# More weight buffers, an even order of blocks, and an earlier ranking in a mixture-of-experts layer

### What is the reference?

```python
def moe_ffn(h, ...):                       # h: 512 tokens x 1024
    scores = sigmoid(xt @ w_router)        # 64 experts
    # the best 4 of 8 groups, the best 8 experts in them, weights scaled to 2.5
    ...
    for each expert e:                     # its tokens, gathered as rows
        y = (silu(rows @ w_gate[e]) * (rows @ w_up[e])) @ w_down[e]
        out[tok] += y * wr[:, None]
    shared = (silu(xt @ ws_gate) * (xt @ ws_up)) @ ws_down
    return routed + shared
# D_MODEL 1024, EXPERT_FF 256: gate and up are 1 MB each for one expert, down 1 MB
```

### Which lines change?

The kernel has six gate/up and six down buffers; to make room, the attention output and the modulation rows lie in one tensor, and the gains of the last layer norm are loaded at the end of the loop instead of ahead of it. The block table spreads the pairs evenly among the single blocks, with the wide ones in two places. The counting and ranking products run ahead of the shared expert's third gate/up product, and the sorting ahead of the fourth. The stores of the shared expert's rows are issued by ScalarE instead of SyncE. The transposes of the overflow table move from ahead of the loop into its first block.

```diff
@@ block_table
+    singles = plain[:9] + wide[:2] + plain[9:20] + wide[2:] + plain[20:]
     blocks = [((0, 0), (0, 1)), ((1, 0), (1, 1)), ((0, 2), (1, 2))]
-    while pairs or plain:
-        blocks += pairs[:1] + plain[:2]
-        pairs, plain = pairs[1:], plain[2:]
-        if len(pairs) == 7:
-            blocks += wide
-            wide = []
+    placed = 0
+    for i, single in enumerate(singles):
+        while placed < len(pairs) and placed * len(singles) <= i * len(pairs):
+            blocks.append(pairs[placed])
+            placed += 1
+        blocks.append(single)
...
-NGU, NDN = 5, 4
+NGU, NDN = 6, 6
...
-        bc = sb("bc", 4096)
-        att = sb("att", 4352)
+        joint = sb("joint", 4352 + 4096)
+        att, bc = joint[:, 0:4352], joint[:, 4352:8448]
...
-        gu_flat = [ring[:, 8192:12288], ring[:, 12288:16384], ring[:, 16384:20480], ring[:, 4096:8192], xres[:, :]]
+        gu_flat = [ring[:, 8192:12288], ring[:, 12288:16384], ring[:, 16384:20480], ring[:, 4096:8192], joint[:, 1024:5120], xres[:, :]]
-        dn_flat = [ring[:, 0:2048], ring[:, 2048:4096], kq[:, 2048:4096], kq[:, 4096:6144]]
+        dn_flat = [ring[:, 0:2048], ring[:, 2048:4096], kq[:, 2048:4096], joint[:, 5120:7168],
+                   kq[:, 0:2048], kq[:, 4096:6144]]
-        ln2 = kq[:, 0:2048]
+        ln2 = joint[:, 1024:3072]
@@ SyncE (store_sh moves to ScalarE, behind each shared_hT)
             load_gu(2)
-            store_sh(0)
+            load_gu(3)
             sp.wait_ge(sh_gu, NT)
-            sp.wait_ge(log_mm, NT)
+            load_gu(4)
             load_dn(2)
-            for t in range(1, NT):
-                store_sh(t)
-            load_gu(3)
+            load_dn(3)
+            load_dn(4)
+            sp.wait_ge(x_stored, 16)
+            load_gu(5)
             sp.wait_ge(sh_dn, NT)
-            sp.dma_start(ln2[:, 0:D], row_bcast("ln2_g", 0, D)).then_inc(ld_ln2, 16)
-            sp.dma_start(ln2[:, D:2 * D], row_bcast("ln2_b", 0, D)).then_inc(ld_ln2, 16)
-            sp.wait_ge(x_stored, 16)
-            load_gu(4)
-            load_dn(3)
+            load_dn(5)
             for j in range(NGU, E):
                 sp.wait_ge(gu_mm, LAST_USE[j - NGU] + 1)
                 load_gu(j)
+            sp.wait_ge(gu_mm, LAST_USE[E - NGU] + 1)
+            sp.dma_start(ln2[:, 0:D], row_bcast("ln2_g", 0, D)).then_inc(ld_ln2, 16)
+            sp.dma_start(ln2[:, D:2 * D], row_bcast("ln2_b", 0, D)).then_inc(ld_ln2, 16)
@@ TensorE, ahead of the loop
             shared_in(1)
+            positions()
             shared_in(2)
-            positions()
-            shared_in(3)
             route_rows()
             route_perm()
             shared_turn(0)
             route_sorted()
+            shared_in(3)
@@ TensorE, the loop (the transposes of the overflow table now go to bank 6)
-            over_rows()
             pe.wait_ge(sh_y, NT)
             row_transposes(0)
             for i in range(NB):
                 row_transposes(i + 1)
+                if i == 1:
+                    pe.wait_ge(ov_done, 1)
                 if i:
                     hidden_transposes(i - 1)
                 gate_up(i)
+                list_info(i + 3)
                 if i == 0:
-                    pe.wait_ge(ov_done, 1)
-                list_info(i + 3)
+                    over_rows()
                 if i:
                     down(i - 1)
```

More of the change, by code:

```diff
@@ L450, in load_dn @@
                 sp.dma_start(dn_flat[j % NDN].rearrange("p (o n) -> p o n", o=1), down_v[bass.ds(ex, 1)].rearrange("o p n -> p o n")).then_inc(ld_dn[j % NDN], 16)
-            def store_sh(t):
-                sp.wait_ge(sh_y, t + 1)
-                sp.dma_start(acc_rows[P * t:P * t + P, :], ysb[t % 2]).then_inc(sh_st[t % 2], 16)
             sp.wait_ge(sc_done, 1 + NT)
@@ L793, in _, with store_sh @@
             nc.scalar.activation(rows_xT, PS[5], ACT.Copy).then_inc(rx_out, 1)
+            def store_sh(t):
+                act.wait_ge(sh_y, t + 1)
+                act.dma_start(acc_rows[P * t:P * t + P, :], ysb[t % 2]).then_inc(sh_st[t % 2], 16)
             shared_hT(0)
@@ L799, in _ @@
                 shared_hT(t)
+                store_sh(t - 1)
+            store_sh(NT - 1)
             def xT_copy(i):
@@ L1130, in over_rows @@
                 pe.wait_ge(ov_col, 1)
-                pe.wait_ge(idx_done, 3)
-                tr(PS[7][0:1, 0:P], ovc[:, 0:1], ident)
-                tr(PS[7][0:1, P:2 * P], ovc[:, 1:2], ident).then_inc(ov_tr, 1)
+                tr(PS[6][0:1, 2 * P:3 * P], ovc[:, 0:1], ident)
+                tr(PS[6][0:1, 3 * P:4 * P], ovc[:, 1:2], ident).then_inc(ov_tr, 1)
             out_proj(0)
@@ L1693, in _ @@
             over_table()
[L1694 to L1698, removed]
             n_over = []
@@ L1720, in _ @@
                 hidden(i)
+                if i == 0:
+                    dve.wait_ge(ov_tr, 1)
+                    V.tensor_copy(ovcode[0:1, 0:2 * OV].rearrange("o (a b) -> o a b", a=2),
+                                  PS[6][0:1, 2 * P:4 * P].rearrange("o (a b) -> o a b", a=2)[:, :, 0:OV]).then_inc(ov_done, 1)
                 indices(i + 3)
```

### Where does the old version spend its time?

One profiled execution on the slowest core, in us unless ns is written; L12 is line 12 of the kernel. 1 busy time (PEld: TensorE's weight loads), 2 busy tenths in 40 slices (PEclk: granted clock), 3 DMA queues, 4 the chain that ended last, 5 costly groups with the idle time before them and its releaser, 6 DMA issues.

```text
span 1154.8 us, 12616 instructions
## 1 busy us (share of the span) xinstructions
PE 1007.4 (87%) x4354; PEld 505.2 (44%) x4355; DVE 476.0 (41%) x1137; ACT 227.7 (20%) x416; POOL 243.2 (21%) x138
## 2 busy tenths in 40 slices
PE   5898878999899989999969979889999996999940
PEld 3344535777445534444434434334444442444410
DVE  0347856777265662233222313313333321332216
ACT  2124444555300201111101101101111110111101
POOL 1036767000000010221212212111221211221113
PEclk9799988999999998999989989989999998999975
DMA  9914425400300456899999989989679997999515
GB/s 362 392 59 173 179 85 233 178 2 1 117 19 37 164 214 244 306 400 376 389 355 392 381 317 373 393 309 356 191 249 408 391 379 293 396 377 346 189 37 202
DMA packets 55910, 296.37 MB, mean 257 GB/s; under 512 B 12066, under 2 KB 12322, under 8 KB 28834
## 3 DMA queue, kind: packets, MB, share of 16 engines
q1 hardware_dynamic: 32228, 199.02, 43.0%
q10 hardware_dynamic: 8640, 62.92, 13.2%
q0 software_dynamic: 14976, 33.59, 11.8%
HBM read 280.79 MB, written 35.65 MB: 274 GB/s over the span
## 4 chain that ended last, share of the span: by engine, by line
PE 59%; DMA 25%; DVE 9%; issue 3%; ACT 2%; SPq 1%; POOL 0%; POOLq 0%; DVEq 0%; ACTq 0%
DMA ring<-in_w_up_dram 18%; PE psum L1071 14%; PE psum L1213 11%; PE psum L1077 6%; PE psum L1047 5%; DVE stat L1350 4%; DMA xm<-h_rows,gidx 4%; PE psum L976 3%; PE psum L937 3%; PE psum L1231 3%; PE psum L988 3%; PE psum L1000 3%; PE psum L1189 3%; DMA ring<-in_w_in_dram 1%; DMA xres<-in_x_dram 1%
## 5 line engine op out<-in xcount | busy, mean ns | idle before, releaser
L1071 PE MATMUL psum<-ring,lnr 128*128 128x512 f32 x416 | 184.4, 597 | 0.2 <-issue 0.2
L1213 PE MATMUL psum<-ring,lnr 128*64 128x512 f32 x480 | 131.4, 635 | 22.1 <-DMA ring<-in_w_up_dram 22.1
L589 POOL DMA_INDIRECT acc_rows<-xm,sidx x52 | 83.0, 1597 | 281.5 <-DVE sidx L1673 238.4
L1661 DVE SCALAR_TENSOR_TENSOR pmix<-psum,iw,pmix 128x256 f32<-128x256 f32 x52 | 25.2, 484 | 271.5 <-ACT pmix L826 271.5
L1071 PEld LDWEIGHTS psum<-ring,lnr 128*128 128x128 f32 x416 | 77.9, 192 | 88.2 <-issue 88.2
L1680 DVE TENSOR_TENSOR xm<-psum,bc 128x1024 f32<-128x1024 f32 x52 | 63.7, 1225 | 98.5 <-PE psum L1077 67.2
L809 ACT ACTIVATE lnr<-psum 128x512 f32<-128x512 f32 x104 | 56.4, 595 | 233.2 <-PE psum L1189 233.2
L543 POOL TENSOR_TENSOR bc<-ring,bc 128x4096 f32<-128x4096 f32 x8 | 72.9, 9114 | 106.4 <-ACT ring L692 106.4
L826 ACT ACTIVATE pmix<-psum 128x256 f32<-128x256 f32 x52 | 19.9, 383 | 370.7 <-PE psum L1071 214.7
L1077 PE MATMUL psum<-ring,vr 128*128 128x512 f32 x200 | 92.3, 604 | 0.0
L1213 PEld LDWEIGHTS psum<-ring,lnr 128*64 128x64 f32 x480 | 41.3, 146 | 88.1 <-issue 88.1
(11 more groups left out here) (243 smaller groups left out, 1329.0 us busy)
## 6 DMA issues: line engine op xcount, KB each, us to landing
ring<-in_w_gate_dram SPq DMA_DIRECT2D x52, 1024.0 KB, 14.1
ring<-in_w_up_dram SPq DMA_DIRECT2D x52, 1024.0 KB, 33.5
ring<-in_w_down_dram ACTq DMA_DIRECT2D x30, 1024.0 KB, 10.9
kq<-in_w_down_dram ACTq DMA_DIRECT2D x30, 1024.0 KB, 12.5
ring<-in_w_mod_dram SPq DMA_DIRECT2D x8, 2048.0 KB, 7.2
xres<-in_w_gate_dram SPq DMA_DIRECT2D x12, 1024.0 KB, 15.8
xres<-in_w_up_dram SPq DMA_DIRECT2D x12, 1024.0 KB, 30.5
ring<-in_w_mod_dram SPq DMA_DIRECT2D x8, 1024.0 KB, 8.9
```

The costliest lines, as they stand in the source:

```text
L589: nc.gpsimd.indirect_dma_start(out=acc_rows, out_offset=bass.IndirectOffsetOnAxis(ap=sidx[:, i % 2:i % 2 + 1], axis=0), in_=ysb[i % 2], in ...
L1071: last = mm(PS[bank].rearrange("p (u f) -> p u f", u=2), lhs(c), w[:, :, c, :], start=(c == 0), stop=(c == DC - 1))
L1213: last = mm(PS[i % 2][r, :].rearrange("p (u f) -> p u f", u=2), x[:, P * c + HALF * h:P * c + HALF * h + HALF], w[h][:, :, c, :], start=(c ...
```

### How long did it take before?

| | us |
|---|---|
| median of 3 runs | 1154.02 (1148.32 to 1154.53) |
| the profiled execution | 1156.71, span 1154.8 |
| TensorE busy | 1007.4 (87% of the span) |
| VectorE busy | 476.0 (41%) |
| ScalarE busy | 227.7 (20%) |
| GpSimd busy | 243.2 (21%) |
| read from and written to DRAM | 280.79 MB and 35.65 MB |

### What was expected?

Loads were taken as the bound: 586 us at full rate against some 600 us left. At most 41 + 14 + 4 = 59 us could go; 14 us stay, so 1154 - 45 = 1109 us, range 1096 to 1132 us.

### Did it help?

Faster: a run takes 1.0% less time than it did.

The changed kernel takes 1143.71 us (median of 4 runs, 1142.05 to 1145.99), against 1154.03 us before (1148.32 to 1154.53). That is 10.3 us less, where 45 us less had been forecast. The ratio on record, which is not the plain quotient of these two medians, is 0.9896, with a 95% interval of 0.9867 to 0.9926. The time lies outside the forecast range of 1096 to 1132 us.

A forecast was written before the change was run, and what follows sets the result against it.

The forecast's parts named there:

- The waits for weights are what can be saved: Expert loop: paired experts' product waited six times for the last up projection, 41.0 us together, the largest saving to be had.
- The slow products: Expert loop: after a wait the clock is low, pair product 9.58 us in place of 7.04 us; 14 us counted for six.
- The loads allow it: 227 MB at 388 GB/s are 586 us, against 600 us left: Stretches from 420 to 1080 us: 227 MB of loads fit if transfers are almost never idle; 586 us against some 600 us.
- About a quarter of the waits stays: Expert loop: about a quarter of the waits and their clock loss, 14 us, was expected to stay.
- the lead of 4.2 MB: Weight loads: the sixth gate/up buffer and two more down buffers add 4.2 MB of lead, 11 us at 388 GB/s.
- The even order of the blocks: Expert loop: spreading pairs and singles evenly removes the clump of wide blocks, where memory ran at 261 GB/s (780 to 840 us).
- Six buffers let the loads run: Expert loop: a sixth gate/up buffer and two more down buffers let loads run further ahead, by 4.2 MB or 11 us.
- The overflow rows' wait goes, 4 us: Ahead of the expert loop: the overflow rows' wait of 4.5 us goes, of which 4 us were counted.
- The way to the slower side, that gathers delay every block: Full queues delay row gathers one more microsecond in each of 52 blocks, about 1160 us; slower had chance 0.03.

### Why was the prediction right in direction and wrong in size?

The main cause of the outcome: the weights come at the pace of the slowest of the 16 DMA engines, and more buffers don't make that one faster. The row gathers and scatters put their filled rows into the lowest partitions of each block (of each half, where two experts share one), and thereby more work on some engines. With the filled rows spread evenly over the partitions, the same bytes and the same buffers, the changed kernel went from 1143.7 to 1102.7 us and its waits for weights from 31.7 to 2.2 us; the kernel before went from 1155.0 to 1109.5 us. That it is DMA engines that lag is inferred from the completion counts of the loads: those of one load lie within 3.1 to 5.0 us ahead of the loop, and up to 46 us apart in it. No trace here names a packet's engine.

- **"The waits for weights are what can be saved": right.** TensorE waited 41.0 us for up projections, and after a wait the pair product ran slower (9.58 us in place of 7.04 us). When the waits did go, by the even spread, 41.1 us went with them in the changed kernel and 45.6 us in the kernel before. The slow products were sized somewhat high: 14 us were counted for six of them, and they cost 11.2 us, as the one behind a wait of 2.3 us took 7.09 us.
- **"The loads allow it: 227 MB at 388 GB/s are 586 us, against 600 us left": this step failed.** 388 GB/s is what all 16 engines do together. Of the loads one must ask what the busiest engine has to do. By the Trainium skill's rule for partitions and engines (DMA: Bandwidth & Descriptors, "The descriptor swizzle"), groups of four partitions for each engine, it moves 390 of the 4096 rows, where the mean is 256. That surplus is 134 x 8 KB = 1.1 MB, 45 us at a sixteenth of 388 GB/s, an estimate. The runs show that the imbalance is what mattered, not the sum of the bytes: with the same bytes spread evenly 41.1 us and 45.6 us went, and 10.5 MB of further gathers into the empty slots cost 5 us instead of 27 us. They don't measure the 45 us themselves, because with the even spread TensorE sets the pace: a block whose weights are there takes it about 11.8 us, 52 blocks take 614 us, and the loop took 618.8 us. That the numbers are alike is partly luck. All 16 together could carry the loads: with the even spread the loop needed the same weights within these 618.8 us and waited 2.2 us for them. The idle DMA time (a mean share of 0.89 to 0.96 in stretches with a wait) was taken for room; by this account it was the idle time of the fast engines.
- **"About a quarter of the waits stays": mis-sized because of that.** Of 55 us of waits and slow products 14 us were to stay. Measured were 41.0 + 11.2 = 52.2 us before and 31.7 + 10.0 = 41.7 us after, so four fifths stayed. Of what was to remove them, the lead of 4.2 MB, "11 us at 388 GB/s", brought all that was gained: with five and four buffers, and the rest of the change kept, the kernel took 1155.8 us. The even order of the blocks, thought to close the idle time in the clump of wide blocks (261 GB/s there), brought nothing: with the old order the kernel took 1142.2 us. In the clump the engines that lag catch up: there the time from a load's first to its last completion count falls from 41.1 to 4.1 us.
- **"Six buffers let the loads run": they let the fast engines run ahead.** The median time from the first to the last of a load's completion counts rose from 27.7 to 32.4 us (21.8 us in the changed kernel with five and four buffers), and from issue of up to its landing from 33.5 to 41.5 us.
- **"The overflow rows' wait goes, 4 us": it went, and came back as another.** The wait of 4.5 us vanished, but TensorE then waited 5.1 us for the shared expert's last tile. The store that frees its buffer took 10.03 instead of 6.56 us, beside weight loads that now start sooner. The loop's first product began 1.3 us earlier, not 4 us.
- **The way to the slower side, that gathers delay every block, didn't happen:** TensorE waited 3.9 us for the row gathers into the main tile, before 4.7 us. Its price was also summed wrongly: one microsecond in each of 52 blocks, with the load waits kept, is 1154 + 52 = 1206 us; the 1160 us are 1109 + 52, with the waits gone.

The direction held because the added lead is real even so: the buffers alone are worth 1155.8 - 1143.7 = 12.1 us in the changed kernel, and with the rows spread evenly in both kernels the whole change is worth 6.8 us.

### What carries over to other kernels?

Mean DMA share and GB/s say how busy the engines are together; a transfer is ready when its slowest engine is. Two equal loads issued back to back on one queue that land far apart (here 17.8 and 41.5 us), and waits for weights in stretches with a mean share under 1 (here 0.89 to 0.96), are signs that the engines are unevenly loaded; then look at what only some partitions do, such as gathers whose empty slots are skipped, and spread it before adding buffers. A load that is started sooner can slow what is on the critical path at that time: here a store beside the earlier loads took 3.5 us more, though no run changed the loads alone.

### What did the runs show of the hardware that was not expected?

- Which slots of a 128-row gather or scatter are filled changes the speed of the plain loads beside it. With the same 33.59 MB of row moves, spreading the slots shortened the kernel by 41.1 us.
- Adding 2560 gathered rows (10.5 MB), all from one row of DRAM, cost 5 us in a kernel that waits for memory.
- A load's 32 completion counts lay within 3.1 to 5.0 us ahead of the loop; in the loop the span grew load by load from 3.7 to 40.3 us and fell back to 8.7 us when the loads paused. With the rows spread evenly its median was 11.6 us instead of 32.4 us. So the lag comes with the row moves and isn't a lasting difference in the engines' speed. Which engines are the slow ones was not seen. The rule by which the rows were spread, groups of four partitions for each engine, comes from the Trainium skill (DMA: Bandwidth & Descriptors, "The descriptor swizzle"). The result agrees with it for indirect row moves: were eight neighbouring partitions served by one engine, the busiest would still have 395 rows of a mean of 256 with the spread slots, and yet the waits went from 31.7 to 2.2 us.
